# A hybrid decoder step on one core: one norm for all tokens, scan steps placed by a list, 32-row state updates, a branch weight in the experts' ring

## The diff under test

- The root-mean-square norm of the three token tiles is worked out at once: ScalarE squares tiles 0 and 2, VectorE tile 1, and one chain of twelve operations gives all three scales (before: three chains of fifteen). The norm's gain is loaded behind the tokens.
- The small parameters are loaded in two sets, and the `params` step stands ahead of the projections of u; `h0`, `bt` and `ct` stand behind the first block of f0.
- The scan steps stand at places in a list, `S5_AT`, where they were spread evenly. The main list has 34 blocks: q0 0-3, v0 4-6, q1 7-10, f1 11-14, v1 15-17, o0 18-21, o1 22-25, gb0 26-29, gb1 30-33. Before, the steps stood behind blocks 1, 2, 4, 6, 8, 10, 12, 14, 16, 17, 19, 21, 23, 25, 27, 29 and 31.
- The front of the second head group begins behind block 1 of o0, where it was block 0.
- The state updates of the sample sequences contract over 32 rows (4 sequences) in place of 64, with a product tile of 64 x 512 in place of 64 x 1024.
- The unit wa0 goes into slot 3, ahead of the experts' chunks, once the mixer's tiles are free; the rotation over slots 0 to 2 moves by one for the units behind it.
- GpSimd's tables are built in other portions.

```diff
 MIX_SLOTS = 3
-SLOT = {u: n % MIX_SLOTS for n, u in enumerate(UNITS)}
-TURN = {u: n // MIX_SLOTS for n, u in enumerate(UNITS)}
-USED = [sum(SLOT[u] == s for u in UNITS) for s in range(MIX_SLOTS)] + [1] * 5
+EXTRA = 3
+IN_ROTATION = [u for u in UNITS if u != "wa0"]
+SLOT = {u: n % MIX_SLOTS for n, u in enumerate(IN_ROTATION)} | {"wa0": EXTRA}
+TURN = {u: n // MIX_SLOTS for n, u in enumerate(IN_ROTATION)} | {"wa0": 0}
+LOADED = [sum(SLOT[u] == s for u in UNITS) for s in range(8)]
+USED = [LOADED[s] + (s >= MIX_SLOTS) for s in range(8)]
...
     steps = [("xt", i, h) for i in range(3) for h in range(2)]
-    steps += proj("u")[0:2] + [("params",)] + proj("u")[2:] + proj("f0") + [("h0",), ("bt", 0), ("bt", 1), ("ct", 0), ("ct", 1)]
+    steps += [("params",)] + proj("u") + proj("f0")[0:1] + [("h0",), ("bt", 0), ("bt", 1), ("ct", 0), ("ct", 1)] + \
+        proj("f0")[1:]
     main = proj("q0", "v0", "q1", "f1", "v1", "o0", "o1", "gb0", "gb1")
...
     behind[("proj", "v1", 2)] += [("decay", 1)]
-    for p, x in zip(proj("o0"), front(1)):
+    for p, x in zip(proj("o0")[1:], (front(1)[0], front(1)[1], front(1)[2] + front(1)[3])):
         behind[p] += x
...
         steps += [p] + behind[p]
-        if t <= T5 and n == S5_FIRST + (len(main) - 4) * t // T5:
+        if n in S5_AT:
             steps += [("bu", t)] * (t < T5) + [("sy", t - 1)] * (t > 0)
             t += 1
-    while t <= T5:
-        steps += [("bu", t)] * (t < T5) + [("sy", t - 1)] * (t > 0)
-        t += 1
     for j in range(KD):
...
-S5_FIRST = 1
+S5_AT = (2, 4, 6, 8, 10, 12, 14, 19, 21, 23, 25, 27, 28, 30, 31, 32, 33)
 STEPS = schedule()
...
         kn = part(114, 3 * W4, "p (t n) -> p t n", t=3)
-        vm = part(120, NB * P, "p (b v) -> p b v", rows=NS_TOK, b=NB)
+        vm = part(120, 4 * P, "p (b v) -> p b v", rows=NS_TOK, b=4)
...
                 sp.dma_start(h2[0:n, i, :], x_tok[i]).then_inc(x_in[i], 16)
-                if i == 0:
-                    sp.dma_start(grow, bcast_rows(a["norm_mix_g"][0], P)).then_inc(gmix_in, 16)
-
-            def small_parameters():
-                dm = lambda dst, src: sp.dma_start(dst, src).then_inc(small_in, 16)
-                dm(rows84[16:24, :], a["hgrn_onorm_g"][0])
-                dm(rows84[76:84, :], a["norm_ffn_g"][0].rearrange("(k p) -> k p", p=P))
-                dm(rows84[24:40, :], a["b_glu"][0].rearrange("(h k) -> h k", k=P))
-                dm(rows84[40:44, :], a["s5_d"][0].rearrange("(h k) -> h k", k=P))
+            sp.dma_start(grow, bcast_rows(a["norm_mix_g"][0], P)).then_inc(gmix_in, 16)
+
+            def s5_parameters():
+                dm = lambda dst, src: sp.dma_start(dst, src).then_inc(s5_in, 16)
                 for r, nme in enumerate(("s5_b_re", "s5_b_im")):
...
                     dm(h0rows[:, r], a[nme][0].rearrange("b (t q) s -> (b t) (q s)", q=2))
+
+            def mixer_tiles_free():
+
+                for h in range(4):
+                    sp.wait_ge(st_out[h], 2 * 16)
+                sp.wait_ge(S["out_done"], 32)
+                sp.wait_ge(S["o_final"], HEADS)
...
                     sp.wait_ge(used[SLOT[u]], TURN[u])
+                if u == "wa0":
+                    mixer_tiles_free()
                 sp.dma_start(ring[SLOT[u]].rearrange("p (k n) -> p k n", k=4 if u in ("za", "zg") else KD),
...
                 if u == "u":
-                    small_parameters()
+                    s5_parameters()
                 if u == "v0":
...
-            for h in range(4):
-                sp.wait_ge(st_out[h], 2 * 16)
-            sp.wait_ge(S["out_done"], 32)
-            sp.wait_ge(S["o_final"], HEADS)
             for q in range(NQ):
...
                 if kind == "params":
-                    pe.wait_ge(small_in, 14 * 16)
+                    pe.wait_ge(small_in, 8 * 16)
                     wait_emptied(pe, st)
...
                 elif kind == "h0":
+                    pe.wait_ge(s5_in, 6 * 16)
                     wait_emptied(pe, st)
...
                     pe.wait_ge(S["vm_done"], GH * g + h + 1)
-                    is_filled(mm(bank(st), kn[0:NS_TOK, 2, h * P:(h + 1) * P],
-                                 vm[:, 4 * i:4 * i + 4, :].rearrange("p b v -> p (b v)"), start=True, stop=True), st)
+                    r = 32 * i
+                    is_filled(mm(bank(st), kn[r:r + 32, 2, h * P:(h + 1) * P],
+                                 vm[r:r + 32, :, :].rearrange("p b v -> p (b v)"), start=True, stop=True), st)
                 elif kind == "o":
...
                 s, turn = chunk_slot(q, c)
-                pe.wait_ge(full[s], 16 * (turn + transfers + (USED[s] if s < MIX_SLOTS else 0)))
+                pe.wait_ge(full[s], 16 * (turn + transfers + LOADED[s]))
                 return s
...
             dm(ldt[:, :], bcast_rows(a["s5_log_dt"][0], P))
+            dm(rows84[16:24, :], a["hgrn_onorm_g"][0])
+            dm(rows84[24:40, :], a["b_glu"][0].rearrange("(h k) -> h k", k=P))
+            dm(rows84[40:44, :], a["s5_d"][0].rearrange("(h k) -> h k", k=P))
+            dm(rows84[76:84, :], a["norm_ffn_g"][0].rearrange("(k p) -> k p", p=P))
             act.wait_ge(S["consts"], 1)
-            for i, (t0, n) in enumerate(TOK):
-                act.wait_ge(x_in[i], 16)
-                if i:
-                    act.wait_ge(S["ss_done"], i)
-                ac(junk[0:n, :], h2[0:n, i, :], ACT.Square, accum_out=ss[0:n, i:i + 1]).then_inc(S["ss_done"], 1)
+            act.wait_ge(x_in[0], 16)
+            link(ac(junk, h2[:, 0, :], ACT.Square, accum_out=ss[:, 0:1]))
+            act.wait_ge(x_in[2], 16)
+            link(ac(junk[0:NS_TOK], h2[0:NS_TOK, 2, :], ACT.Square, accum_out=ss[0:NS_TOK, 2:3]))
+            act.sem_inc(S["ss_done"], 1)
             for st in STEPS:
...
                 elif kind == "params":
-                    act.wait_ge(small_in, 14 * 16)
+                    act.wait_ge(small_in, 8 * 16)
                     for q in range(2):
...
                                   pattern=[[SEQ_S, NB]], channel_multiplier=-1))
+            for i in range(2):
+                last = gp.tensor_copy(seq4[32 * i:32 * i + 32, :], seqm[32 * i:32 * i + 32, 4 * i:4 * i + 4])
+            link(last)
             gp.iota(par_i[:, 0:1], pattern=[[0, 1]], base=0, channel_multiplier=1)
...
                     if t < T5 - T5Q:
-                        for n in ((0, 1, 2), (3, 4, 5), (6, 7), ())[t % T5Q]:
+                        for n in ((0, 1, 2, 3), (4, 5, 6), (7,), ())[t % T5Q]:
                             level(t // T5Q + 1, n)
...
                     link(TT(w, y, y, ALU.mult))
-                    link(TT(w, w, ms, ALU.mult))
-                    link(TS(w, w, -0.5, 1.5, ALU.mult, ALU.add))
-                    link(TT(y, y, w, ALU.mult))
-                return y
-
+                    link(STT(w, w, -0.5, ms, ALU.mult, ALU.mult))
+                    link(STT(y, w, 1.5, y, ALU.add, ALU.mult))
+
+            dve.wait_ge(S["consts"], 1)
+            dve.wait_ge(x_in[1], 16)
+            link(STT(xn[:, 1, :], h2[:, 1, :], 1.0, h2[:, 1, :], ALU.mult, ALU.mult, accum_out=ss[:, 1:2]))
+            dve.wait_ge(S["ss_done"], 1)
+            rsqrt_rows(0, P, 3)
+            dve.wait_ge(gmix_in, 16)
             for i, (t0, n) in enumerate(TOK):
-
-                dve.wait_ge(S["ss_done"], i + 1)
-                y = rsqrt_rows(i, n)
-                dve.wait_ge(gmix_in, 16)
                 if i == 2:
                     dve.wait_ge(filled[BANK[("xt", 0, 1)][0]], BANK[("xt", 0, 1)][1] + 1)
-                STT(xn[0:n, i % 2, :], h2[0:n, i, :], y, grow[0:n, :], ALU.mult, ALU.mult).then_inc(S["xn_done"], 1)
+                STT(xn[0:n, i % 2, :], h2[0:n, i, :], rs[0:n, 1, i:i + 1], grow[0:n, :], ALU.mult, ALU.mult).then_inc(
+                    S["xn_done"], 1)
             C = lambda i: cf[:, i, :]
...
                 dve.wait_ge(S["consts"], 2)
+                dve.wait_ge(s5_in, 6 * 16)
                 cr, ci = bt(C(14), CG), bt(C(15), CG)
...
                         wait_filled(dve, ("dss", (hh - 1) // GH, (hh - 1) % GH, 1))
-                    TT(vm[:, :, :], vn[0:NS_TOK, 2, h * P:(h + 1) * P].unsqueeze(1).broadcast_to([NS_TOK, NB, P]),
-                       bt(seqm[:, :], P), ALU.mult).then_inc(S["vm_done"], 1)
+                    TT(vm[:, :, :], vn[0:NS_TOK, 2, h * P:(h + 1) * P].unsqueeze(1).broadcast_to([NS_TOK, 4, P]),
+                       bt(seq4[:, :], P), ALU.mult).then_inc(S["vm_done"], 1)
                 elif kind == "dss":
```

More of the change, by code:

```diff
@@ L319, in mixer_moe @@
         seqm = sb("seqm", [NS_TOK, NB])
+        seq4 = sb("seq4", [NS_TOK, 4])
         rev = sb("rev", [P, NE])
@@ L346, in mixer_moe @@
         small_in = sem("small_in")
+        s5_in = sem("s5_in")
         late_in = sem("late_in")
```

## The program it belongs to

```python
h = rmsnorm(x, norm_g)                      # (320, 1024)
proj = h @ w_in                             # (1024, 6656)
q, f_raw, i_in, o_gate, u, gate_a, gate_b = jnp.split(proj, IN_SPLITS, axis=-1)
f = lb + (1.0 - lb) * jax.nn.sigmoid(f_raw)
o, s_hg_new = hgrn2_recurrence(q * HG_SCALE, 1.0 - f, i_in, jnp.log(f), s_hg)   # 8 heads, dk = dv = 128
# per sequence: S_new = exp(b_last) * S + sum_s (k_s exp(b_last - b_s)) v_s^T
o = rms_per_head(o) * onorm_g * jax.nn.silu(o_gate)
y_a = o @ w_branch_a                        # (1024, 1024)
y_s5, s_re_new, s_im_new = s5_branch(u, ...)  # complex diagonal scan, 32 groups x 64 states
za, zg = jnp.split(jax.nn.gelu(y_s5) @ w_glu + b_glu, 2, axis=-1)
merged = jax.nn.sigmoid(gate_a) * y_a + jax.nn.sigmoid(gate_b) * (za * jax.nn.sigmoid(zg))
x = x + merged @ w_out
x = x + hier_moe(rmsnorm(x, norm_ffn_g), ...)  # 32 experts of 1024 x 512, top 2 of one group of 8
y = rmsnorm(x, norm_final_g)
```

## Where the time went without the edit

| | |
|---|---|
| median of 3 runs | 1005.46 us (1003.68 to 1010.54) |
| the profiled execution's own time | 1007.23 us |
| its span | 1005.2 us |
| mean granted clock of TensorE | 0.909 |
| TensorE busy | 832.9 us (83%) |
| VectorE busy | 401.4 us (40%) |
| DMA | 255.52 MB, mean 254 GB/s |

### Profiler output for the unedited kernel

One profiled execution on the slowest core, in us unless ns is written; L12 is line 12 of the kernel. 1 busy time (PEld: TensorE's weight loads), 2 busy tenths in 40 slices (PEclk: granted clock), 3 DMA queues, 4 the chain that ended last, 5 costly groups with the idle time before them and its releaser, 6 DMA issues.

```text
span 1005.2 us, 11153 instructions
## 1 busy us (share of the span) xinstructions
PE 832.9 (83%) x4194; PEld 452.1 (45%) x4194; DVE 401.4 (40%) x1032; ACT 154.7 (15%) x239; POOL 166.2 (17%) x331
## 2 busy tenths in 40 slices
PE   3987999986999999899998957576695769898784
PEld 2653566633666567567455413123141324242321
DVE  4539886568884732111157512022120204131124
ACT  3120122452125221000032000000000000000001
POOL 1286863614830210000000000000000000000000
PEclk9998998896997999999997978789797979898998
DMA  8530331322413130423938999999999999999992
GB/s 260 201 101 34 134 99 60 126 65 83 127 31 126 30 145 14 174 87 108 353 149 334 431 430 425 427 427 431 427 427 427 426 427 427 427 428 428 427 410 76
DMA packets 67470, 255.52 MB, mean 254 GB/s; under 512 B 13540, under 2 KB 31576, under 8 KB 56536
## 3 DMA queue, kind: packets, MB, share of 16 engines
q1 hardware_dynamic: 51208, 246.74, 61.0%
q10 hardware_dynamic: 16208, 8.05, 2.9%
HBM read 248.61 MB, written 6.18 MB: 253 GB/s over the span
## 4 chain that ended last, share of the span: by engine, by line
PE 58%; DMA 30%; DVE 7%; issue 2%; SPq 1%; ACT 1%; POOL 0%; DVEq 0%; ACTq 0%; PEldq 0%
PE bank L584 26%; DMA arena<-in_w_exp_up_dram 10%; DMA arena<-in_w_exp_gate_dram 10%; DMA arena<-in_w_exp_down_dram 9%; PE bank L821 8%; PE bank L698 3%; PE bank L838 3%; PE bank L577 2%; PE bank L666 2%; PE bank L599 2%; PE bank L648 1%; PE bank L609 1%; PE bank L610 1%; PE bank L804 1%; DMA arena<-in_w_branch_a_dram 1%
## 5 line engine op out<-in xcount | busy, mean ns | idle before, releaser
L584 PE MATMUL bank<-arena 128*128 128x320 f32 x960 | 283.0, 455 | 7.4 <-DMA arena<-in_w_branch_a_dram 4.1
L584 PEld LDWEIGHTS bank<-arena 128*128 128x128 f32 x960 | 189.3, 200 | 98.1 <-issue 26.9
L821 PE MATMUL bank<-arena 128*32 128x512 f32 x1152 | 154.9, 699 | 92.8 <-DMA arena<-in_w_exp_gate_dram 66.6
L821 PEld LDWEIGHTS bank<-arena 128*32 128x32 f32 x1152 | 44.8, 126 | 195.9 <-issue 194.2
L1849 DVE TENSOR_TENSOR arena<-bank,arena 128x512 f32<-128x512 f32 (+1 forms) x54 | 37.3, 691 | 225.6 <-PE bank L804 224.6
L838 PE MATMUL bank<-arena 128*32 128x512 f32 x576 | 67.1, 618 | 12.6 <-DMA arena<-in_w_exp_down_dram 9.2
L791 PE MATMUL bank<-arena 128*128 128x128 f32 (+1 forms) x384 | 68.2, 308 | 0.0
L791 PEld LDWEIGHTS bank<-arena 128*128 128x128 f32 (+1 forms) x384 | 52.2, 188 | 21.2 <-issue 6.7
L838 PEld LDWEIGHTS bank<-arena 128*32 128x32 f32 x576 | 19.8, 113 | 53.9 <-issue 43.9
L804 PE MATMUL bank<-arena 128*128 128x512 f32 (+1 forms) x108 | 42.4, 609 | 0.9 <-ACT arena L1174 0.9
L1891 DVE TENSOR_TENSOR arena<-bank,arena 128x512 f32<-128x512 f32 x9 | 9.5, 1058 | 80.0 <-issue 80.0
(11 more groups left out here) (360 smaller groups left out, 911.7 us busy)
## 6 DMA issues: line engine op xcount, KB each, us to landing
arena<-in_w_exp_gate_dram SPq DMA_DIRECT2D x32, 2048.0 KB, 22.0
arena<-in_w_exp_up_dram SPq DMA_DIRECT2D x32, 2048.0 KB, 23.1
arena<-in_w_exp_down_dram SPq DMA_DIRECT2D x29, 2048.0 KB, 20.1
arena<-in_w_in_dram SPq DMA_DIRECT2D x13, 2048.0 KB, 8.7
arena<-in_w_exp_down_dram SPq DMA_DIRECT2D x12, 512.0 KB, 18.8
out_hg_s_dram<-arena ACTq DMA_DIRECT2D x8, 512.0 KB, 3.2
arena<-in_w_glu_dram SPq DMA_DIRECT2D x2, 2048.0 KB, 7.9
arena<-in_w_branch_a_dram SPq DMA_DIRECT2D x2, 2048.0 KB, 8.8
```

Of the source, the lines that this page charges most:

```text
L584: last = mm(bank(st, NT), w[:, k, j * P:(j + 1) * P], act[:, k, :], start=k == 0, stop=k == kt - 1)
L821: last = mm(ps[b][g * CAP:(g + 1) * CAP, :], xT[:, k, g * CAP:(g + 1) * CAP], w, start=k == 0, stop=k == KD - 1)
```

## A guess before measuring

Bound by TensorE's order of work up to about 530 us, then by the experts' weights through DMA. Terms -5 -5.4 -11.8 -4.1 -2 +7, or -21 us, with 2 kept back: 986 us, range 977 to 996.

## Measured

| | before | after |
|---|---|---|
| median | 1004.57 us (1003.66 to 1010.54, 4 runs) | 980.73 us (979.65 to 982.56, 4 runs) |
| span of the profiled execution | 1005.2 us | 977.9 us |
| mean granted clock | 0.909 | 0.914 |
| TensorE busy | 832.9 us | 824.7 us |
| VectorE busy | 401.4 us | 380.3 us |

The account below looks back on a forecast made before the run.

Parts of the forecast that it names:

- The half that loads experts passes a gain through whole: Behind about 530 us, DMA-bound by experts' weights: what the token mixer saves should arrive at the end nearly whole.
- The waits among the logs and decays: Second head group: TensorE's waits of 7.00 us for bank 2 and 4.79 us for state copies go, -11.8 us.
- The wait for h: First part: S5 parameters begin earlier, GpSimd's tables are ready sooner, and TensorE's 5.4 us wait goes.
- One norm: Start of the kernel: one norm in place of three serial ones brings the first projection 5 us forward.
- The branch weight: Branch weight in slot 3 arrives early, so TensorE's wait for it goes, -4.1 us.
- The ring with a slot that is free sooner: Experts' weight loads: starting with a slot free sooner gives little of the queue's 32.1 us wait, -1 us.
- 32-row updates: State updates: they halve a VectorE product that is rarely the last wait, -1 us.
- The bunched last steps: End of gb1: last scan steps one projection apart, VectorE's step longer than that, and zg needs the last gelu, +7 us.
- 2 us kept back for the clock behind new stalls: Allowance on the summed gain: 2 us held back for the granted clock after new stalls.

## Review

### Why the time fell by 24 us, and where the prediction was right and wrong

The prediction was 986 us (977 to 996), the measured time 980.7. The main cause is the schedule around VectorE's slow chains: where the scan steps stand, the later start of the second head group's front, and the order of GpSimd's table work. A scan step is one step of the S5 scan: two input matmuls, work on VectorE and GpSimd, two output matmuls. The three changes (places, front, table work) put alone into the kernel before gave 992.2 us, some 13 us below it (ratio 0.987); taking back only the places of the scan steps in the changed kernel cost 15.6 us (996.4 us). The new places pay little alone: 4.7 us (1001.7 us). The other four parts, taken back one at a time, cost 6.7 us (the branch weight), 3.2 (the norm), 1.9 (the parameters' steps) and 0.5 (the 32-row updates), which is about the rest; each of the last three is within the spread of the runs.

What happens is this. TensorE runs its queue in order, and a scan step's matmuls need banks that VectorE must have emptied. Before, two scan steps stood between the logs and the decays of the second head group, and TensorE waited 7.0 and 4.8 us for VectorE. A low clock came with these waits: the granted clock was 0.50 in the 2.5 us between them and 0.70 in the 8.1 us behind them, which loses another 3.7 us. With the steps moved and nothing else, VectorE's chain comes free sooner, but TensorE comes to it sooner still: it waited 5.5 us for the decayed keys, and up to 3.8 us at once for GpSimd in the last scan steps. With one projection more ahead of the second head group's front and the tables in other portions the first was gone and the longest of the second was 1.6 us.

Point by point:

- **The half that loads experts passes a gain through whole.** Right: from the first expert matmul the spans are 460.9 and 460.1 us.
- **The waits among the logs and decays, -11.8 us.** Right as to the waits, and as to both moves, the steps away from there and a covering projection ahead of the front: both waits went, and both came back (7.3 and 4.8 us) when the steps were put back. Without the projection the changed kernel took 983.9 us, 3.2 more, and waited 4.6 us for the decayed keys. Two things were off. The price was too small by the slow-clocked stretches (3.7 us, above). And the 4.8 us wait was put down to the copies of the scan's state; what ended it is the emptied bank of the scan's outputs, behind the copies in the same queue.
- **The wait for h (the states of a scan step, the imaginary half of which GpSimd makes) near 89 us, -5.4 us by earlier parameters.** The wait went, but not for the reason given. With only the scan steps moved and the parameters late, the stage from the first block of q0 to that of v0 took 20.8 us, against 31.8 before and 19.2 in the changed kernel, and no wait for GpSimd was left in it; with the parameters early and the steps at their old places 2.9 us of it stayed. So moving the steps is enough, and the parameters alone take about half. Putting their steps back late in the changed kernel cost 1.9 us (982.6 us). Of the 12.6 us of this stage some 3.8 are a scan step that moved to a later stage, 1.3 and 5.4 are waits, and the rest goes with the granted clock, 0.84 before and 1.00 after.
- **One norm, -5 us.** Too large: putting the three norms back cost 3.2 us (983.9 us, with ranges that overlap), and the first projection is 2.05 us earlier. The params transpose now stands ahead of it, and ScalarE and VectorE wait for the tokens' transfers first: VectorE's scaled tile is ready at 13.4 us where the first of the three was at 11.4.
- **The branch weight, -4.1 us.** Too small: with this weight back in the rotation over slots 0 to 2 the kernel took 987.4 us, 6.7 more. The wait is 4.0 us, and behind it the granted clock was 0.62 for 6.4 us. The two levels are 1.2 and 2.4 GHz, and it had been at the upper one (1.00) ahead of the wait. "TensorE: Matmul & The Clock Gate" of the Trainium skill says, in "Part 1: The HAM clock gate", that the slow clock is the default and activity releases it; the trace agrees in that the clock, 1.00 ahead of the 4.0 us wait, was 0.62 behind it. In the kernel before the clock behind the same wait was 0.73, so there it was worth 5.8 us; the stage is only 4.4 us shorter after the change, since it now begins at a low clock (0.72 in its first 6 us, behind the last scan steps).
- **The ring with a slot that is free sooner, -1 us.** Right to be small: nothing measurable, 519.4 us from the first matmul of w_out to the end with the weight in the rotation and 519.2 with it in slot 3.
- **32-row updates, -1 us.** Small, as it said, but it left out half of what happened. It spoke of VectorE's product; TensorE's busy time for the updates fell too, from 15.8 to 9.2 us, and in the head whose timeline was read a wait for the bank that VectorE empties took most of it back. With 64 rows the kernel took 981.2 us, 0.5 more, which is no difference.
- **The bunched last steps, +7 us.** Right in size: four waits in the last scan steps (5.7 us) and one for the gelu (1.2 us) make 6.9 us. The engine was not the one named: the prediction had VectorE release TensorE, and the four waits ended with GpSimd's part of the step. The low clock behind them (0.72 for 6 us) is another 1.7 us.
- **2 us kept back for the clock behind new stalls.** This is the step that failed most plainly, beside the cause given for the wait for h. The prediction priced every wait at its own length and then counted the clock as a loss. On balance the runs show it the other way: where a wait goes, the slow stretch behind it goes too. The 4.0 us wait was worth 6.5 us of span, and the 11.8 us of the second head group had 3.7 us of slow clock with them. New waits do bring slow clock, as the prediction said (1.7 us behind the last steps), but less than the old ones took away; the mean granted clock rose from 0.909 to 0.914.

That 986 came within 6 us of 980.7 is in part luck: the norm and the early parameters were priced too high, the branch weight, the second head group and the clock too low, and these errors are of opposite sign.

What stays open is how the 8 to 10 us that the later front and GpSimd's portions added to the list divide between them: they weren't run apart, nor without the list. Nor was the list run with only its early or only its middle part moved.

### What to carry to other kernels

Where several engines walk one list of steps in order, read which engine ends each wait of the slowest queue, then move out of that stretch the steps that load this engine, and put independent matmuls in their place; test the moves together, since one alone may only shift the wait (4.7 us alone, some 13 with its two companions). Price a TensorE wait by its length and the slow-clocked stretch behind it. A shorter operation is worth little where the next one waits for another engine's eviction: look at who starts last, not at busy time.

### What the runs showed of the hardware

Two matmuls that contract over different 32 rows of the same tiles overlapped more than two over the same 64 rows. The groups of the kernel before and after (busy us and mean ns of one behind the bar):

```profile
L648 PE MATMUL bank<-arena 64*128 64x512 f32 x32 | 15.8, 613 | 0.6 <-PE bank L584 0.6
```

```profile
L653 PE MATMUL bank<-arena 32*128 32x512 f32 x32 | 9.2, 636 | 0.6 <-PE bank L588 0.6
```

One matmul is no shorter (613 and 636 ns), but 32 of them take 9.2 us of busy time in place of 15.8, so more of them is hidden behind one another. The Trainium skill, "TensorE: Matmul & The Clock Gate", section "Part 3: Packing small matmuls — row/col tiling", says that matmuls on different row groups run at the same time in the array; the trace agrees, with 1.13 us for a head's two updates where 64 rows took 1.98. Whether two 32-row matmuls on the same rows would take as long as the 64-row pair wasn't tried.

Two kernels with equal work up to 35 us can differ by some 2 us in a single profile: the 64 matmuls of u took 17.5 us after the change and 19.2 us with 64-row updates, which act only later; the trace gives 1.00 as the granted clock of both stretches and doesn't show the cause. A difference of that size between two spans says nothing.
